# The fourth z product of a two-layer hybrid backbone set beside the last turns of the delta stage

## The chip, the cores and the metric

One core of one Trainium2 chip. The metric is the time of one execution in microseconds on the device; three runs of the kernel before took 2471.72, 2473.12 and 2473.44 us, median 2473.12. TensorE multiplies matrices, VectorE and ScalarE work elementwise, GpSimd multiplies masks, SyncE issues the DMAs. Each engine runs its own instructions in order and waits on semaphores that the others raise.

## The reference

Two layers over 256 latent and 256 context tokens of width 1024, all in float32:

```
h += 1/2 gate1 * SwiGLU(mod1(RMSNorm(h)))
p  = mod2(RMSNorm(h)) @ w_in        # gMLP, q k v (3 x 512), z (512), a b, attention, gates
h += gate2 * W_o(sum_b sigmoid(g_b) * P_b(branch_b))      # b: gMLP, DeltaNet, attention
h += 1/2 gate3 * SwiGLU(mod3(RMSNorm(h)))
```

The DeltaNet branch runs in two directions over all tokens. A recurrence over chunks multiplies a state; per chunk the reference inverts a triangle:

```
q, k, v = silu(conv5(qkv)); q, k normalised
decay   = exp(gam[i] - gam[j]) for i >= j          # gam: running sum of log decays
m       = strict lower part of (beta k) k^T * decay
t_inv   = (I + m)^-1;  u = t_inv (beta v);  w = t_inv (beta k exp(gam))
v_new = u - w s;  o = (q exp(gam)) s + (q k^T * decay) v_new;  s = s exp(g_last) + ... v_new
branch  = rms_norm(o) * silu(z)
```

In the second layer only the 256 latent tokens are needed behind the mixing, so q, z, gates and outputs have 256 columns there.

## The kernel before

Features lie on the 128 partitions and tokens on the columns, 512 wide. Weights come from HBM in panels of 1 MB through a ring of three. Each panel has two halves; ScalarE rounds a half (`round_half`, L999, w_hi), VectorE subtracts to get the rest (`rest_of_half`, L2208, w_lo), and TensorE multiplies three times (high by high, low by high, high by low; `split_matmul`, L1571). There are three buffers for halves: a half is rounded when the half three before is used (`half_used`), and the panel's place in the ring is free when its second w_lo is done. `splits.upto`, `splits.half` and `splits.past` say where in ScalarE's and in VectorE's own order a half is made. `std` makes one product of 128 output features: eight chunks of three matmuls, into one of four banks in turn (`bank_of`, by the product's number). If it is given a generator (`within`), it takes one piece of it after each chunk.

**First norm** (layer 0). Eight panels of 1 MB carry the first modulations. In TensorE's loop of `first_products` a pass q multiplies panel q (L1664), turns the one before (L1674), and from the fourth pass on multiplies chunk q - 3 of the first two weight halves. `weights.both()`, which waits for both halves of w_lo, stands in pass 2. ScalarE and VectorE make one half in each of their first two passes.

**Delta stage.** Twelve q, k and v products go through a convolution on VectorE (L2628) and a Silu on ScalarE. Then come four z products; behind each, TensorE turns one head's keys and values to tokens (`turn`, L1898), and ScalarE keeps them (`keep_keys` L1292, `keep_values` L1300) and takes Silu of z (L1317). Behind the four, TensorE waits for all keys and values, makes decay rows for both directions (`decay`) and the grams k k^T, and four steps j follow.

A step takes one tile of 128 tokens (two chunks) per direction d. VectorE masks the decay rows (`decays`, L2720), multiplies the gram by them (L2737) and by beta (L2740), makes the first X from it (L2742 by the level's mask, L2745 plus identity, L2750 the transpose), and keeps a corner block (L2758). ScalarE takes exponentials (L1369, L1372) and copies each even step's gram to where z product 3's weights lay (`keep_gram`, L1378), for the odd step to use. Five levels n double the inverted block: GpSimd masks (L966), TensorE's `first_half` makes Y, ScalarE copies it (L1409), `second_half` makes X Y, VectorE subtracts (L2765) and transposes (L2769). Directions 0 and 1 alternate. Work of the step's neighbours stands beside the levels in TensorE's order (`beside_level`): outputs of the step before at level 1, `key_query` of even steps at 2, `keyed` at 3, decay rows of the next step at 5, direction 0's between the level's first and second halves, direction 1's behind them. VectorE has scores (L2714), new states (L2681, L2685) and keyed values (L2694) behind its levels. The matmuls of all these helpers are recorded at L1951.

Behind z product 3 both engines also make the two halves of the first merge panel, ahead of the steps.

## Time and profile before

| what | value |
|---|---|
| profiled execution | 2464.47 us, its span 2462.7 us |
| TensorE matmul busy | 2379.8 us, 97% |
| VectorE, ScalarE, GpSimd busy | 1459.8, 950.3, 136.4 us |
| chain that ended last | TensorE 90%, VectorE 4%, ScalarE 3%, issue 2%, DMA 1% |
| matmuls of the delta helpers (L1951) in that chain | 7% |
| delta stage from the z products to the first gate product | about 664 to 814 us and 2003 to 2139 us |
| mean granted TensorE clock | 0.989 |

An engine's busy time is what its instructions took; small matmuls overlap, so a busy TensorE is not one at its peak. The chain is followed back from the last instruction, at each step to what released it. A wait in brackets is the idle time of the engine just before the instruction, with what ended it.

### The profile page before, as it was taken

The numbers are of one execution on the slowest core, as the hardware profiler recorded it, in microseconds if no ns is written. First come the engines' busy times: TensorE is split into PE (matmuls) and PEld (weight loads), VectorE is DVE, ScalarE is ACT, GpSimd is POOL, SyncE is SP. The second block draws the span as 40 slices with busy tenths as digits, with TensorE's granted clock in tenths as the row PEclk, the third lists the DMA queues.
The fourth block names the chain that finished last, engine by engine and source line by source line (L and its number), as shares of the span: only waits on it lengthen the run. The fifth ranks groups of instructions, "written<-read, shape, count | busy, mean of one in ns | idle before, by whom it ended". The sixth has DMA issues, their size and how long they took to land.

```text
span 2462.7 us, 37725 instructions
## 1 busy us (share of the span) xinstructions
PE 2379.8 (97%) x15740; PEld 2015.9 (82%) x15740; DVE 1459.8 (59%) x2273; ACT 950.3 (39%) x1552; POOL 136.4 (6%) x170
## 2 busy tenths in 40 slices
PE   6999999999989999999999999999999988999999
PEld 4888888867878888888888888888887778898999
DVE  6877666346668466587655553333354668667655
ACT  4322223356554422242222232222244764544543
POOL 0000000003034000000000000000000204200000
PEclk8999999999999999999999999999999999999999
DMA  7545443211210143335554432222322220044554
GB/s 295 209 183 192 173 156 116 103 35 52 86 36 3 52 154 137 120 120 205 188 197 169 160 113 89 103 98 91 110 101 83 98 90 3 19 174 174 184 189 171
DMA packets 44664, 309.68 MB, mean 126 GB/s; under 512 B 5072, under 2 KB 6224, under 8 KB 7632
## 3 DMA queue, kind: packets, MB, share of 16 engines
q1 hardware_dynamic: 44208, 306.00, 34.1%
q8 instruction: 126, 2.06, 0.3%
q10 hardware_dynamic: 288, 1.27, 0.2%
q14 instruction: 42, 0.34, 0.0%
HBM read 306.20 MB, written 1.05 MB: 125 GB/s over the span
## 4 chain that ended last, share of the span: by engine, by line
PE 90%; DVE 4%; ACT 3%; issue 2%; DMA 1%; SPq 0%; DVEq 0%; ACTq 0%
PE bank L1571 76%; PE bank L1951 7%; PE bank L1564 2%; PE bank L1864 1%; PE bank L1887 1%; DVE u_lo L2256 1%; DMA first_panels<-in_wts 1%; DVE w_lo L2208 1%; PE bank L1583 1%; ACT w_hi L999 1%; PE bank L1873 1%; PE bank L1805 1%; DVE sq L2248 0%; PE bank L1664 0%; PE bank L1595 0%
## 5 line engine op out<-in xcount | busy, mean ns | idle before, releaser
L2208 DVE TENSOR_TENSOR w_lo<-ring,w_hi 128x1024 fp32r<-128x1024 f32 x420 | 510.6, 1224 | 665.6 <-ACT w_hi L999 660.7
L1571 PE MATMUL bank<-u_hi,w_hi 128*128 128x512 f32 (+1 forms) x2272 | 813.5, 358 | 20.8 <-DVE u_lo L2256 12.1
L1571 PE MATMUL bank<-u_hi,w_lo 128*128 128x512 f32 (+1 forms) x2272 | 802.2, 353 | 0.0
L1571 PE MATMUL bank<-u_lo,w_hi 128*128 128x512 f32 (+1 forms) x2272 | 802.0, 353 | 0.0
L999 ACT ACTIVATE w_hi<-ring 128x1024 fp32r<-128x1024 f32 x420 | 443.3, 1059 | 817.7 <-PE bank L1571 802.8
L1571 PEld LDWEIGHTS bank<-u_hi,w_hi 128*128 128x128 f32 x2272 | 430.2, 189 | 89.7 <-issue 16.1
L1571 PEld LDWEIGHTS bank<-u_lo,w_hi 128*128 128x128 f32 x2272 | 430.2, 189 | 59.2
L1571 PEld LDWEIGHTS bank<-u_hi,w_lo 128*128 128x128 f32 x2272 | 430.5, 189 | 57.3
L1571 PE MATMUL bank<-hidden_hi,w_hi 128*128 128x512 f32 (+1 forms) x722 | 258.1, 357 | 0.0
L1571 PE MATMUL bank<-hidden_hi,w_lo 128*128 128x512 f32 (+1 forms) x722 | 257.4, 356 | 0.0
L1571 PE MATMUL bank<-hidden_lo,w_hi 128*128 128x512 f32 (+1 forms) x722 | 257.3, 356 | 0.0
L1951 PE MATMUL bank<-work 64*64 64x64 f32 (+1 forms) x3472 | 189.1, 235 | 21.5 <-DVE work L2750 9.7
L1951 PEld LDWEIGHTS bank<-work 64*64 64x64 f32 (+1 forms) x3472 | 169.0, 147 | 37.7 <-issue 12.7
L1571 PEld LDWEIGHTS bank<-hidden_hi,w_hi 128*128 128x128 f32 x722 | 135.7, 188 | 21.5 <-issue 1.6
L1571 PEld LDWEIGHTS bank<-hidden_lo,w_hi 128*128 128x128 f32 x722 | 135.7, 188 | 19.9
L1571 PEld LDWEIGHTS bank<-hidden_hi,w_lo 128*128 128x128 f32 x722 | 135.7, 188 | 19.7
L947 POOL TENSOR_TENSOR work<-work,small 128x512 f32<-128x512 f32 (+1 forms) x48 | 42.8, 897 | 1690.4 <-DVE small L2601 1690.2
L2189 DVE SCALAR_TENSOR_TENSOR ada_sum<-ring,cond,ada_sum 128x1024 f32<-128x1024 f32 x98 | 125.5, 1281 | 0.6
L1050 ACT ACTIVATE hidden_hi<-sg 128x512 fp32r<-128x512 f32 (+1 forms) x88 | 49.9, 579 | 146.7 <-DVE sg L2334 146.7
L2334 DVE TENSOR_TENSOR sg<-sg,bank 128x512 f32<-128x512 f32 (+1 forms) x88 | 53.2, 617 | 64.2 <-PE bank L1571 64.2
L1057 ACT ACTIVATE sg<-bank 128x512 f32<-128x512 f32 (+1 forms) x88 | 46.7, 536 | 114.9 <-PE bank L1571 114.9
L2189 DVE SCALAR_TENSOR_TENSOR rt<-ring,cond,rt 128x1024 f32<-128x1024 f32 x70 | 89.6, 1280 | 0.0
(257 smaller groups left out, 2465.0 us busy)
## 6 DMA issues: line engine op xcount, KB each, us to landing
ring<-in_wts SPq DMA_DIRECT2D x280, 1024.0 KB, 4.8
first_panels<-in_wts SPq DMA_DIRECT2D x8, 1024.0 KB, 5.7
h<-in_x SPq DMA_DIRECT2D x8, 256.0 KB, 4.7
par<-in_par ACTq DMA_DIRECT2D x2, 620.0 KB, 3.8
out<-h SPq DMA_DIRECT2D x8, 128.0 KB, 3.5
cst<-in_cst SPq DMA_DIRECT2D x1, 724.0 KB, 6.9
mod_par<-in_mod SPq DMA_DIRECT2D x1, 96.0 KB, 5.5
cond<-in_c SPq DMA_DIRECT2D x1, 8.0 KB, 1.9
```

What stands on the lines that cost most here:

```text
L947: pool.tensor_tensor(some, some, ri[:, a % 4:a % 4 + 1].to_broadcast([P, keys.stop]), ALU.mult).then_inc(att_scaled, 1)
L999: act.activation(w_hi[:, b % HALVES, :], half_source(n % RING, part), ACT.Copy).then_inc(weights_rounded, 1)
L1050: act.activation(h_hi[:, 2 * i + c, 0:w], sg[:, c, 0:w], ACT.Copy).then_inc(hidden_rounded, 1)
L1057: act.activation(sg[:, c, 0:w], bank[(q0 + c) % 4][:, 0:w], ACT.Silu).then_inc(drained["a"], 1)
L1564: last = weights.used(pe.matmul(out, lhsT, rhs, start=n == 0, stop=n == len(parts) - 1))
L1571: last = weights.used(pe.matmul(out, lhs[a], rhs[b], start=start and n == 0, stop=stop and n == 2))
L1583: last = pe.matmul(bank[7 - unit % 2][32 * j:32 * j + 32, 0:256], C("pick")[:, 32 * s:32 * s + 32], total[:, j, :], start=s == 0, stop=s = ...
L1805: last = pe.transpose(bank[4 + n % 2][0:QK, hd * P:(hd + 1) * P], tile[:, at:at + QK], ident)
L1951: return pe.matmul(out, lhsT, rhs, start=start, stop=stop)
L2189: last = stt(total, panel[:, kk, :, :], cond[:, k, s:s + 1], total, ALU.mult, ALU.add)
L2208: tt(w_lo[:, b % HALVES, :], half_source(n % RING, part), w_hi[:, b % HALVES, :].bitcast(F32), ALU.subtract).then_inc(panel_left[n % RING] ...
L2334: tt(sg[:, c, 0:w], sg[:, c, 0:w], bank[(q0 + 2 + c) % 4][:, 0:w], ALU.mult).then_inc(drained["v"], 1)
```

## The change

- z product 3 is made behind the third turns with a generator: the last two turns, the decay rows of step 0 and its two grams lie between its chunks. Its bank is the one of z product 0; the first state's product waits for its drain. ScalarE takes its Silu in step 0, ahead of the gram copies.
- z product 2's halves are asked for one product earlier; VectorE makes the merge panel's halves at level 3 of steps 0 and 1, ScalarE ahead of step 0. VectorE masks the first decay rows before it inverts the key norms.
- Work beside a level stands behind the second halves for both directions, except at level 5.
- Key-query products move to level 1 in step 0, scores to level 2 there; the next step's decay rows are made at levels 4, 3 and 5 of steps 0, 1 and 2.
- VectorE tells GpSimd of the step's matrix behind the addition of the identity instead of ahead of the first mask.
- In the first norm both halves of the first weights are made ahead of the loop, and TensorE waits for them a pass later.

```diff
+QUERY_LEVEL = {0: 1, 2: 2}
+SCORE_LEVEL = (2, 2, 3, 2)
+DECAY_LEVEL = (4, 3, 5)
...
+        def bank_number(key):
+            return (number[key] + (1 if key[1:] == ("z", 3) else 0)) % 4
         def bank_of(key):
-            return bank[number[key] % 4]
+            return bank[bank_number(key)]
...
-                    if q < 2:
+                    if q == 0:
+                        splits.half()
                         splits.half()
...
                 def z_silu(c):
-                    if c == 1:
+                    if c == 0:
+                        splits.half()
+                    elif c == 1:
                         splits.upto(START[l, "z"] + 2)
-                    elif c == 3:
-                        splits.upto(START[l, "z"] + 3)
...
-                z_silu(3)
                 keep_keys(3)
                 keep_values(3)
...
                 act.wait_ge(factors_ready, l + 1)
+                splits.upto(START[l, "z"] + 3)
                 for j in range(4):
...
+                    if j == 0:
+                        z_silu(3)
                     if j % 2 == 0:
                         for d in range(2):
                             keep_gram(d, j)
...
-                        if n == 4 and j % 2 == 0:
+                        if j % 2 == 0 and n == SCORE_LEVEL[j] + 1:
                             for d in range(2):
                                 if queried(l, d, j):
                                     keep_scores(d, j)
...
             def free_bank(key):
                 q = number[key]
-                if q >= 4:
+                if key[1:] == ("z", 3):
+                    wait_drained(pe, (key[0], "z", 0))
+                elif q >= 4:
                     wait_drained(pe, q - 4)
...
-                    if q == 2:
+                    if q == 3:
                         both = weights.both()
...
-                for i in range(4):
-                    std([(l, "z", i)], w, u, None, 0, key_sums() if i == 0 else None)
+                def turn_keys(i):
                     pe.wait_ge(keys_kept, 4 * l + i)
                     turn(bank[5], kT[:, i, :]).then_inc(keys_turned, 1)
+                def turn_values(i):
                     pe.wait_ge(conv_silu, 12 * l + 9 + i)
                     pe.wait_ge(values_kept, 4 * l + i)
                     turn(bank[6], vT[:, i % 2, :]).then_inc(values_turned, 1)
-                pe.wait_ge(keys_rooted, l + 1)
-                pe.wait_ge(keys_kept, 4 * (l + 1))
-                pe.wait_ge(values_kept, 4 * (l + 1))
-                pe.wait_ge(gamma_read, l + 1)
+                for i in range(3):
+                    std([(l, "z", i)], w, u, None, 0, key_sums() if i == 0 else None)
+                    turn_keys(i)
+                    turn_values(i)
...
                     elif d == 0:
-                        wait_drained(pe, (l, "z", 3))
+                        wait_drained(pe, (l, "z", 2))
...
                 def state(d, j):
+                    if d == j == 0:
+                        wait_drained(pe, (l, "z", 3))
...
-                for d in range(2):
-                    decay(d, 0)
+                def key_grams(d, j):
+                    if l or j:
+                        pe.wait_ge(y_kept[d], (l * 4 + j) * LEVELS)
+                    each(lambda hd, c, t: mm(TWO[d][:, c], kT[:, hd, t], kT[:, hd, t]), d, j).then_inc(kk_made[d], 1)
+                def first_step():
+                    yield
+                    turn_keys(3)
+                    yield
+                    turn_values(3)
+                    yield
+                    pe.wait_ge(gamma_read, l + 1)
+                    decay(0, 0)
+                    decay(1, 0)
+                    yield
+                    pe.wait_ge(keys_rooted, l + 1)
+                    pe.wait_ge(keys_kept, 4 * (l + 1))
+                    key_grams(0, 0)
+                    yield
+                    pe.wait_ge(values_kept, 4 * (l + 1))
+                    key_grams(1, 0)
+                    while True:
+                        yield
+                std([(l, "z", 3)], w, u, None, 0, first_step())
...
-                        elif n == 2 and j % 2 == 0 and queried(l, d, j):
+                        elif j % 2 == 0 and n == QUERY_LEVEL[j] and queried(l, d, j):
                             key_query(d, j)
                         elif n == 3 and j:
                             keyed(d, j)
-                        elif n == LEVELS - 1 and j < 3:
+                        if j < 3 and n == DECAY_LEVEL[j]:
                             decay(d, j + 1)
...
-                        beside_level(n, 0)
+                        if n == LEVELS - 1:
+                            beside_level(n, 0)
                         for d in range(2):
                             second_half(n, d)
-                        beside_level(n, 1)
+                        for d in range(1 if n == LEVELS - 1 else 0, 2):
+                            beside_level(n, d)
...
+                splits.half()
+                splits.half()
                 for q in range(DC + 1):
                     if q < DC:
                         modulated(q)
                         scaled(q)
-                    if q < 2:
-                        splits.half()
...
                     if c == 10:
-                        splits.upto(START[l, "z"] + 2)
-                splits.upto(START[l, "z"] + 3)
-                dve.wait_ge(keys_rooted, l + 1)
...
-                dve.wait_ge(keys_kept, 4 * (l + 1))
-                dve.wait_ge(values_kept, 4 * (l + 1))
+                        splits.half()
+                splits.upto(START[l, "z"] + 2)
...
                 for d in range(2):
                     decays(d, 0)
+                dve.wait_ge(keys_rooted, l + 1)
...
-                        tt(mt[:, d, :, :], mt[:, d, :, :], per_head(betas(d, j), BLOCK), ALU.mult).then_inc(mt_ready[d], 1)
-                        dve.wait_ge(mt_ready[d], it + 1)
+                        step(tt(mt[:, d, :, :], mt[:, d, :, :], per_head(betas(d, j), BLOCK), ALU.mult))
+                        step.wait()
...
-                        step(tt(XT[:, d, :, :], XT[:, d, :, :],
-                                C("ident_block").unsqueeze(1).to_broadcast([P, HEADS, BLOCK]), ALU.add))
-                        step.wait()
+                        tt(XT[:, d, :, :], XT[:, d, :, :],
+                           C("ident_block").unsqueeze(1).to_broadcast([P, HEADS, BLOCK]), ALU.add).then_inc(mt_ready[d], 1)
+                        dve.wait_ge(mt_ready[d], it + 1)
...
+                        if j < 2 and n == 3:
+                            splits.half()
...
-                        if n == (2 if j % 2 else 3):
+                        if n == SCORE_LEVEL[j]:
                             for d in range(2):
                                 if queried(l, d, j):
                                     scores(d, j)
```

## Rows read from the trace of the kernel before

**Rows 1.** Waits of TensorE over the span: line and releaser, us in total, times, longest.
```profile
PE bank L1571 <- DVE w_lo L2208: 7.9, 9, 2.8
...
PE bank L1951 <- DVE work L2750: 9.7, 4, 3.1
...
PE bank L1951 <- ACT work L1300: 4.4, 2, 2.9
```

**Rows 2.** Timeline of TensorE, first norm: start, us, engine, line, op, [idle before <- releaser].
```profile
22.29 1.93 PE L1664 MATMUL bank<-first_panels,cond 128*32 128x256 f32 x16 [0.85 <-DMA first_panels<-in_wts]
24.15 1.02 PE L1674 MATMUL bank<-cst,first_parts 128*128 128x2 f32 x4
27.71 1.93 PE L1664 MATMUL bank<-first_panels,cond 128*32 128x256 f32 x16 [2.55 <-DVE w_lo L2208]
```

**Rows 3.** Timeline of VectorE, the same stretch.
```profile
16.91 3.35 DVE L2404 RECIPROCAL first_root<-first_root 128x512 f32<-128x512 f32 x1 [3.01 <-ACT first_root L1099]
...
22.74 1.22 DVE L2208 TENSOR_TENSOR w_lo<-ring,w_hi 128x1024 fp32r<-128x1024 f32 x1
```

**Rows 4.** Stretches: us, busy of PE, PEld, DVE, ACT, POOL, granted clock, DMA share, GB/s.
```profile
20.00:30.00 10.00, 6.60 (x58) 3.41 (x51) 5.73 (x13) 3.82 (x8) 0.00 (x0) 0.59 0.98 393
703.00:706.00 3.00, 2.51 (x48) 2.54 (x48) 2.03 (x4) 0.38 (x1) 2.91 (x4) 0.50 0.02 5
```

**Rows 5.** Chain that ended last, by time: start, us, what.
```profile
30.59 2.77 PE bank L1571 x6
...
679.86 5.74 PE bank L1571 x24
```

**Rows 6.** Timeline of TensorE, layer 0, from the last z product to level 1.
```profile
694.28 1.08 PE L1951 MATMUL bank<-gamma_rows,row_of 96*128 96x128 f32 x8 [1.48 <-ACT work L1300]
695.20 2.00 PE L1951 MATMUL bank<-work 128*128 128x128 f32 x16
700.34 0.68 PE L1951 MATMUL bank<-work 64*64 64x64 f32 x16 [3.14 <-DVE work L2750]
703.49 0.80 PE L1951 MATMUL bank<-work 64*64 64x64 f32 x10 [2.47 <-DVE work L2750]
```

**Rows 7.** Timeline of ScalarE, layer 1, z products.
```profile
2012.44 1.28 ACT L1287 ACT_TABLE_LOAD   x1
2013.74 0.63 ACT L1287 ACTIVATE work<-work 128x512 f32<-128x512 f32 x1
2014.27 1.99 ACT L999 ACTIVATE w_hi<-ring 128x1024 fp32r<-128x1024 f32 x2
...
2016.43 0.58 ACT L1292 ACTIVATE work<-bank 128x512 f32<-128x512 f32 x1
2016.90 1.14 ACT L1300 ACTIVATE work<-bank,small 128x128 f32<-128x128 f32 x4
```

**Rows 8.** Timeline of TensorE, layer 1, behind the last z product.
```profile
2027.07 1.08 PE L1951 MATMUL bank<-gamma_rows,row_of 96*128 96x128 f32 x8 [2.95 <-ACT work L1300]
...
2033.12 1.12 PE L1951 MATMUL bank<-work 64*64 64x64 f32 x16 [2.12 <-DVE work L2750]
2036.27 1.02 PE L1951 MATMUL bank<-work 64*64 64x64 f32 x14 [2.02 <-DVE work L2750]
```

**Rows 9.** Chain that ended last, layer 0, step 1, level 2: between its two halves.
```profile
734.30 0.02 issue
```

**Rows 10.** Timeline of TensorE, layer 0, step 2, start of level 5.
```profile
774.31 1.47 PE L1951 MATMUL bank<-work 64*64 64x64 f32 x32 [0.61 <-DVE work L2765]
```

**Rows 11.** Timeline of VectorE, layer 0, step 1, levels 4 to 5.
```profile
743.77 1.08 DVE L2694 SCALAR_TENSOR_TENSOR work<-bank,small,work 128x128 f32<-128x128 f32 x4
744.83 1.13 DVE L2720 SCALAR_TENSOR_TENSOR work<-bank,small,cst 128x128 f32<-128x128 f32 x4
```

**Rows 12.** Groups by line, delta stage of layer 0: count, busy us, mean ns, idle before.
```profile
L2745 DVE TENSOR_TENSOR work<-work,cst 128x256 f32<-128x256 f32 x8 | 6.6, 831 | 0.3
...
L2742 DVE TENSOR_TENSOR work<-work,cst 128x256 f32<-128x256 f32 x8 | 3.4, 425 | 0.3
```

More of the change, by code:

```diff
@@ L2053, in beside_level @@
                             keyed(d, j)
-                        elif n == LEVELS - 1 and j < 3:
+                        if j < 3 and n == DECAY_LEVEL[j]:
                             decay(d, j + 1)
-                    for d in range(2 if j % 2 == 0 else 0):
-                        if it:
-                            pe.wait_ge(y_kept[d], it * LEVELS)
-                        each(lambda hd, c, t: mm(TWO[d][:, c], kT[:, hd, t], kT[:, hd, t]), d, j).then_inc(kk_made[d], 1)
+                    if j == 2:
+                        for d in range(2):
+                            key_grams(d, j)
                     if j:
@@ L2654, in _ @@
                     if c == 10:
-                        splits.upto(START[l, "z"] + 2)
-                splits.upto(START[l, "z"] + 3)
-                dve.wait_ge(keys_rooted, l + 1)
-                step(dve.reciprocal(inverse, key_norm))
-                step.wait()
-                steps_of = beta.rearrange("p t (d c) -> p t d c", d=2)
-                for _ in range(2):
-                    step(tt(steps_of, steps_of, inverse.unsqueeze(2).to_broadcast([P, 4, 2, HEADS]), ALU.mult))
-                    step.wait()
-                dve.wait_ge(keys_kept, 4 * (l + 1))
-                dve.wait_ge(values_kept, 4 * (l + 1))
+                        splits.half()
+                splits.upto(START[l, "z"] + 2)
                 FRESH, STATE = DELTA_BANKS[l]
@@ L2725, in _ @@
                     decays(d, 0)
+                dve.wait_ge(keys_rooted, l + 1)
+                step(dve.reciprocal(inverse, key_norm))
+                step.wait()
+                steps_of = beta.rearrange("p t (d c) -> p t d c", d=2)
+                for _ in range(2):
+                    step(tt(steps_of, steps_of, inverse.unsqueeze(2).to_broadcast([P, 4, 2, HEADS]), ALU.mult))
+                    step.wait()
+                dve.wait_ge(keys_kept, 4 * (l + 1))
+                dve.wait_ge(values_kept, 4 * (l + 1))
                 for j in range(4):
@@ L2739, in _ @@
                         dve.wait_ge(kk_read[d], 2 * it + 1)
-                        tt(mt[:, d, :, :], mt[:, d, :, :], per_head(betas(d, j), BLOCK), ALU.mult).then_inc(mt_ready[d], 1)
-                        dve.wait_ge(mt_ready[d], it + 1)
+                        step(tt(mt[:, d, :, :], mt[:, d, :, :], per_head(betas(d, j), BLOCK), ALU.mult))
+                        step.wait()
                         step(tt(XT[:, d, :, :], mt[:, d, :, :],
@@ L2744, in _ @@
                         step.wait()
-                        step(tt(XT[:, d, :, :], XT[:, d, :, :],
-                                C("ident_block").unsqueeze(1).to_broadcast([P, HEADS, BLOCK]), ALU.add))
-                        step.wait()
+                        tt(XT[:, d, :, :], XT[:, d, :, :],
+                           C("ident_block").unsqueeze(1).to_broadcast([P, HEADS, BLOCK]), ALU.add).then_inc(mt_ready[d], 1)
+                        dve.wait_ge(mt_ready[d], it + 1)
                         if it:
```

## The prediction

> **What bounds the kernel now.** I read the page's busy shares first: TensorE is at 97% and the chain that ended last is 90% TensorE's own, so time can only come out of TensorE's idle stretches, of stretches at its lower clock, or of work taken off its path. Then the waits of TensorE by releaser: three lines are what this change touches in the mixing stage [rows 1]: 9.7 us behind the transposes of L2750, 7.9 us behind w_lo (0.3 and 2.8 of it ahead of z products), 4.4 us behind the value copies of L1300; a fourth, in the first norm, is 2.55 us [rows 2]. Last the timelines of three stretches: 20 to 37 us, and the start of the delta stage in each layer. The reader is to see there that TensorE's queue holds a wait at its head while work that depends on nothing late (the fourth z product) has already been spent.
>
> The sum is made in the profiled execution: span 2462.7 us, 2464.47 us with what lies around it. The runs shown have a median of 2473.12 us, 8.65 us more; I take the difference over unchanged.
>
> **First norm.** After the third panel's products (from 22.29) and a turn TensorE is done at 25.17 and waits to 27.71 for the second half of w_lo, because `weights.both()` stands ahead of the fourth panel's products [rows 2]. Behind the change both halves are rounded before the loop: VectorE's two subtractions of 1.22 us [rows 3] follow the reciprocal, which ends at 20.26, and end at about 22.7. The first modulation moves from 21.5 to 22.7, its scaled chunk to 24.0; the second modulation waits for TensorE until 25.2 in any case, so the 1.2 us is covered. On ScalarE the second w_hi ends near 20.4, before the next bank is there at 20.9. The next panel follows the one that ended the wait at 22.29 by 1 MB at 393 GB/s [rows 4], 2.7 us, and is there at 25.0. So the 2.55 us go: **-2.5 us**. Ends: 0 if the panel is late by as much; -3.5 if the lower clock, at which the first six 512-column matmuls took 2.77 us where 24 take 5.74 in layer 0 [rows 5], also ends a panel earlier.
>
> **Layer 0, fourth z product.** Before, z product 3 runs bare, then TensorE waits 1.48 us for L1300, does decay rows (1.08) and grams (2.00), waits 3.14, runs the first half of level 1 for direction 0 at 700.34 and waits 2.47 to 703.49 for direction 1 [rows 6]. One bare z product is the 5.74 us of rows 5, 0.72 per chunk. Now: the wait of 0.30 us ahead of z product 2 goes (its half is asked for one product earlier), and z product 3 starts at about 685.7. In it lie two turns (0.5 each), two decays and two grams: 5.7 + 1.0 + 1.1 + 2.0 = 9.8, end 695.5. The six new waits inside stand at the head of TensorE's queue, with the rest of the product behind them; the copies that they ask for are ScalarE's (0.58 and 1.14 us a product [rows 7]) and are done about one chunk ahead here.
> What is late next is ScalarE. From the last value copy (690.0): table load 1.28, exponentials of both directions until the masked rows of direction 1 (692.3) plus 1.1, small factors 0.8: 694.2. Then what the change puts ahead of the first gram copy: two w_hi of the merge (1.99), a table load back to Silu (1.28), z product 3's Silu and two gram copies (0.5 each) [rows 7]: 698.5 for the first copy, 699.0 for the second. VectorE, from 693.0 with 3.15 us a direction before (the distance of 700.34 and 703.49) and 0.4 less now, is ready at 698.4 and GpSimd's mask at 698.9. So the first half of direction 1 starts at 699.3 instead of 703.49: **-4.2 us**. Ends: -2 if the waits in the product cost 2 us; -7 if ScalarE's tail overlaps with VectorE's better than I lay it out.
>
> **Layer 1.** The same with halved products (256 columns). Before: 2.84 us of the 7.9 for w_lo ahead of z product 2, then 2.95, 2.12 and 2.02 us [rows 8]. Now z product 2 follows at 2013.6, z product 3 starts at 2017.5; its chunks are 0.375 us, so ScalarE's copies set it: keep of keys 2 at 2018.4, of values 2 at 2019.4, and it ends near 2025.1. No query gains here at step 0, so ScalarE's tail is 1.1 us shorter: gram copies at 2028.8 and 2029.3, mask at 2029.6, direction 1 at 2029.7 instead of 2036.27: **-6.6 us**. Ends: -4 and -8.5.
>
> **The clock.** The idle stretches before were followed by a fall of the granted clock to 0.50 (1.2 GHz) over layer 0's first level [rows 4]; in layer 1 the first group takes 1.12 us where its twin at 700.34 took 0.68 [rows 6, 8]. Behind the change TensorE still idles 3.2 us (layer 0) and 3.7 us (layer 1) between the product's end and the first level, so I take the fall as it was: **0**. If it stays at 2.4 GHz, about five groups of 16 small matmuls take 0.68 instead of 1.12 us; they overlap, so I count 0.3 each, -1.5 a layer. If it lasts twice as long: +1.5.
>
> **Beside work in one run.** Per level TensorE's instructions are the same. Where nothing stands between first and second halves, it waits 0.02 us for the copies [rows 9]; that is the new price of a level with beside work, 0 to 0.1. In exchange VectorE's chain starts earlier in the level. It pays at step 2: there scores and keyed values (VectorE) make level 5 wait 0.61 us [rows 10], and with both halves ahead of the run that slack is there: **-0.6 us a layer**, ends 0 and -0.9.
>
> **Decay rows, scores and merge halves in the steps.** Before, the rows (2 x 0.55 us of issue) stand in level 5, where VectorE is the late one: at step 1 it does keyed values (1.08) and masks the next rows (1.13, to 745.96 [rows 11]) before level 5's X; the rows cost nearly nothing there. At level 3 (step 1) they lie on TensorE's path, 1.2 us, and level 5 gives back 0.2: +1.0 a layer. At step 0 they cover the merge half (1.22 us, up to 2.4 if GpSimd doubles it as it doubles L2745 [rows 12]) and the scores come a level earlier: +0.5. Step 2 keeps level 5. Sum **+1.5 us a layer**, ends 0 and +3. The w_lo of the merge that stood on VectorE ahead of the delta stage is in the -4.2 and -6.6.
>
> **GpSimd's first mask.** Beside the mask L2745 takes 0.83 us against 0.42 of its twin L2742 [rows 12]. Moved behind it, 0.4 us of VectorE's time goes per direction, but the mask (0.7 to 0.9) now ends later than the transpose (0.45), so direction 1 gains only direction 0's part, and at odd steps the next product reads two SBUF operands beside the mask. Step 0 is in the sums above, step 2 waits for ScalarE: **-0.4 us a layer**, ends +0.5 and -0.8.
>
> Sum: -2.5 - 4.2 - 6.6 + 2 x (-0.6 + 1.5 - 0.4) = -12.3. Profiled execution 2452.2; the runs **2460.8 us**.
>
> **A rule against it.** The change adds a switch of tables to Silu and one back to Exp in each layer. The row shows 1.28 us, and what stands behind it starts 0.02 us after [rows 7]. The Trainium skill ("ScalarE: Activation LUTs", What ACT_TABLE_LOAD costs) has a drain beside the load, about 2.66 us a switch; by that the four switches would cost 5.5 us more and the time would be 2466.3. The trace speaks against it.
>
> **Rivals.**
> 1. The clock does not fall: -3.0 more, 2457.8. For it: the idle stretch is shorter than the 3.14 + 2.47 and 2.95 + 2.12 + 2.02 of before. Against: it is still one piece. 17%.
> 2. A switch of tables costs twice its row when it stands between dependent work: four times 1.28, 2465.9. Against: the load of rows 7 starts ahead of the wait. 11%.
> 3. The gain is not in the first level: ScalarE's copies hold z product 3 so long that the first level starts when it did, and only the first norm (-2.5), the w_lo waits (-3.1) and the steps (+1.0) remain: 2468.5, no change by measure. For it: layer 1's chunks are short and every one waits for ScalarE. It needs 4.2 us more on ScalarE in each layer. 15%.
> 4. Slower: the turns, rows and grams thin out z product 3, the clock falls already in it and stays through step 0. Price by rows 5: a 512-column matmul 0.46 instead of 0.24 us, 24 of them 5.3; turns, rows and grams (4.1 us) by the same ratio 1.9, 3.7; 24 groups of step 0 at 0.3, 7.2: 16.2 in layer 0, 13.6 in layer 1 with its halved product: +17.5 in all, 2490.6. The sign turns once the low stretches cost over 12.3 us, two fifths of that. For it: grams and turns already stand behind the bare product before. Against: TensorE has no gap in there, and 700.34's group still ran at 0.68 us, behind the first gap of 3.14 [rows 6]. 4%.
> That the change does not do what it says is in 3: the product moves, but what waits behind it is ScalarE.
>
> **How the numbers follow.** Forecast 53%, with 2457 to 2465 from the ends above. Measured runs differ by 0.07%; 0.2%, about what can be told from no change, is 4.9 us, so faster means under 2468.2. Faster: the forecast, rivals 1 and 2, and a third of rival 3, 0.53 + 0.17 + 0.11 + 0.05 = 0.86, less 0.06 where the forecast's ends add up the wrong way (0.04 of it no change, 0.02 slower): 0.80. Same 0.10 + 0.04, slower 0.04 + 0.02. The range takes in rivals 1 and 2 and half of 3: 2455 to 2469.5.
>
> **What would show it.** Right: no wait at L1664 for w_lo near 25 us; z product 3 of about 9.8 and 7.5 us with turns, rows and grams in it; first level of layer 0 released by ScalarE's L1378 gram copy, some 4 us sooner; no 0.61 us wait at step 2's level 5; L2745 at 0.42. Wrong: gaps inside z product 3, the first level's wait still at VectorE's transposes, step 1 not longer by about 1 us, or levels with beside work longer than the sum of their matmuls.

## The result, and the profile after

The changed kernel took 2450.52 us (median of 5 runs, 2450.02 to 2454.03) against 2473.0 (5 runs, 2471.72 to 2473.44): ratio 0.9917, 95% interval 0.9904 to 0.9931, or -20.5 us by it. The forecast was 2460.8, with 2455.0 to 2469.5 as the range: right in direction, wrong in size. The traces differ by less: span 2448.2 against 2462.7, -14.5 us. The other 8 us stand between the runs of the kernel before and its own profiled execution (2473.12 against 2464.47); the changed kernel has no such distance (2450.52 against 2450.02). In two later comparisons, on two chips, the ratio was 0.9949 both times (-12.6 us), which is that of the forecast, 2460.8 / 2473.12 = 0.9950. (In the second of them one run of either kernel, of 4777.6 and 5748.33 us, fell into a slow state and is left out below.)

Where the 14.5 us of the traces arise, by the start of the same instruction in the timeline of either (us):

| instruction | before | after | difference |
|---|---|---|---|
| first matmul | 14.04 | 13.50 | -0.54 |
| fourth panel's products, first norm | 27.71 | 25.97 | -1.74 |
| last chunk's turns, first norm | 46.28 | 45.76 | -0.52 |
| z product 2, layer 0 | 679.86 | 676.45 | -3.41 |
| level 1, direction 1, layer 0 | 703.49 | 696.66 | -6.83 |
| gate products, layer 0 | 814.30 | 807.65 | -6.65 |
| z product 2, layer 1 | 2016.62 | 2006.93 | -9.69 |
| level 1, direction 1, layer 1 | 2036.27 | 2023.26 | -13.01 |
| gate products, layer 1 | 2138.81 | 2125.20 | -13.61 |
| last matmul | 2459.74 | 2445.30 | -14.44 |

Between 46 and 680 us 0.55 came with the wait ahead of z product 2 that went (0.30 us by its row), and 2.33 is a stretch at 1.2 GHz that the trace of before has and that of after has not. The windows of before, then of after (us; busy PE, PEld, DVE, ACT, POOL; granted clock; DMA share; GB/s):

```profile
414.00:421.00 7.00, 6.87 (x31) 6.74 (x32) 4.16 (x12) 3.03 (x7) 0.00 (x0) 0.52 0.07 29
```

```profile
414.00:421.00 7.00, 6.50 (x55) 6.28 (x54) 5.64 (x16) 3.79 (x9) 0.00 (x0) 1.00 0.00 1
```

The change touches nothing there, and copies of the changed kernel have the stretch again: such falls come and go between executions of one program. No edit touches what lies behind the last gate products either (0.83 us), and the first matmul starts at 12.9 to 14.5 us in the sixteen traces, in no order of the kernels (0.54 here). So I count 3.7 of the 14.5 us as chance.

The waits of TensorE over the span of after, the answer to [rows 1]:

```profile
PE bank L1963 <- ACT products_kept L1385: 9.1, 4, 4.3
PE bank L1583 <- DVE w_lo L2247: 4.9, 7, 2.0
PE bank L1963 <- DVE work L2804: 4.6, 9, 0.6
```

The 9.7 us behind VectorE's transposes and the 4.4 behind the value copies are gone, and w_lo has lost two of its nine waits (3.0 us). In exchange ScalarE's gram copy takes 9.1 (1.1 before), and the waits for VectorE's subtraction of a level, 2.4 us in four before, are 4.6 in nine.

The timeline of TensorE, first norm [rows 2], and of ScalarE near its end:

```profile
22.12 1.93 PE L1676 MATMUL bank<-first_panels,cond 128*32 128x256 f32 x16
23.98 1.01 PE L1686 MATMUL bank<-cst,first_parts 128*128 128x2 f32 x4
25.97 0.66 PE L1676 MATMUL bank<-first_panels,cond 128*32 128x256 f32 x4 [0.97 <-DMA first_panels<-in_wts]
...
45.76 0.61 PE L1686 MATMUL bank<-cst,first_parts 128*128 128x2 f32 x4 [1.69 <-ACT first_parts L1097]
```

```profile
44.38 1.06 ACT L1006 ACTIVATE w_hi<-ring 128x1024 fp32r<-128x1024 f32 x1 [2.58 <-DMA ring<-in_wts]
45.34 0.37 ACT L1097 ACTIVATE first_parts<-bank 128x256 f32<-128x256 f32 x1
```

The wait for w_lo is gone; a late panel takes its place (0.97 us), and at the end ScalarE's w_hi of the next panel, itself waiting for its transfer, stands in front of the last chunk's copy and so holds TensorE for 1.69 us.

The first step of the delta stage. TensorE in layer 0, then in layer 1 [rows 6, 8]; then ScalarE, VectorE and GpSimd of layer 0:

```profile
691.73 0.40 PE L1583 MATMUL bank<-u_lo,w_hi 128*128 128x512 f32 x1
695.78 2.50 PE L1963 MATMUL bank<-work 64*64 64x64 f32 x42 [3.65 <-ACT products_kept L1385]
...
2017.78 0.28 PE L1583 MATMUL bank<-u_lo,w_hi 128*128 128x256 f32 x1
2022.38 1.87 PE L1963 MATMUL bank<-work 64*64 64x64 f32 x30 [4.32 <-ACT products_kept L1385]
```

```profile
691.23 2.00 ACT L1006 ACTIVATE w_hi<-ring 128x1024 fp32r<-128x1024 f32 x2
693.26 1.28 ACT L1325 ACT_TABLE_LOAD   x1
694.55 0.60 ACT L1325 ACTIVATE sq<-bank 128x512 f32<-128x512 f32 x1
695.04 1.08 ACT L1385 ACTIVATE products_kept<-bank 128x512 f32<-128x512 f32 x2
```

```profile
695.00 0.45 DVE L2789 STREAM_TRANSPOSE work<-work 128x256 f32<-128x256 f32 x1
```

```profile
692.30 0.72 POOL L973 TENSOR_TENSOR work<-work,cst 128x256 f32<-128x256 f32 x1 [97.64 <-DVE work L2784]
695.04 2.51 POOL L973 TENSOR_TENSOR work<-work,cst 128x256 f32<-128x256 f32 x3 [2.02 <-DVE work L2784]
```

This is the layout of the forecast: two w_hi, a table load, the Silu, and only then the two gram copies, the first ending at 695.6, where direction 0 starts at 695.78 with its mask done at 693.0 and its transpose before. Behind the load the Silu starts 0.01 us later, so the switch costs its row.

Step 2, level 5 of layer 0 [rows 10], and VectorE's masked row [rows 12, line L2745 of before]:

```profile
769.48 0.66 PE L1963 MATMUL bank<-gamma_rows,row_of 96*128 96x128 f32 x4
770.07 1.14 PE L1963 MATMUL bank<-work 64*64 64x64 f32 x31
```

```profile
L2784 DVE TENSOR_TENSOR work<-work,cst 128x256 f32<-128x256 f32 x8 | 3.4, 425 | 0.3
```

The wait of 0.61 us is gone, and the row takes 0.425 us instead of 0.831.

### The profile page after: what moved, and what is told of

Same layout as the page of the kernel before. It is cut to its first block, busy times and chain, and to the rows that moved or that the text cites. A ratio compares the mean times of both kernels' runs of the same rounds, so it can differ in the third digit from the quotient of the medians.

```text
span 2448.2 us, 37726 instructions
## 1 busy us (share of the span) xinstructions
PE 2373.4 (97%) x15740; PEld 2009.5 (82%) x15740; DVE 1456.4 (59%) x2273; ACT 955.9 (39%) x1556; POOL 133.2 (5%) x170
## 4 chain that ended last, share of the span: by engine, by line
PE 88%; DVE 5%; ACT 3%; issue 1%; DMA 1%; SPq 0%; POOL 0%; DVEq 0%; ACTq 0%
PE bank L1583 76%; PE bank L1963 5%; PE bank L1576 2%; PE bank L1876 1%; DMA first_panels<-in_wts 1%; PE bank L1899 1%; DVE u_lo L2295 1%; ACT w_hi L1006 1%; PE bank L1595 1%; PE bank L1885 1%; DVE sq L2287 1%; PE bank L1817 1%; DVE work L2804 0%; DVE w_lo L2247 0%; DMA ring<-in_wts 0%
## 5 line engine op out<-in xcount | busy, mean ns | idle before, releaser
L1583 PE MATMUL bank<-u_hi,w_hi 128*128 128x512 f32 (+1 forms) x2272 | 812.7, 358 | 18.2 <-DVE u_lo L2295 12.6
```

The source lines that it names most:

```text
L1583: last = weights.used(pe.matmul(out, lhs[a], rhs[b], start=start and n == 0, stop=stop and n == 2))
```

## The experiments

Each stage is read from the trace of an experiment too: the time of a step between the same two groups of TensorE repeats within 0.03 us from one execution to the next where the clock is whole. The time of a step is taken from the group of direction 1 behind the five levels (that of the corner block) back to the same group of the step before; step 0 from direction 1 of level 1. The stage runs from that group of level 1 to the gate products: 110.99 and 101.94 us in after. (The 96.2 and 86.9 us of three expectations are not the distance of these groups; only differences are compared with them.)

**The first norm's part undone in the changed kernel, and alone in the kernel before** (a_norm_old, b_norm_new).

```diff
 ScalarE, VectorE:
-                    if q == 0:
-                        splits.half()
-                        splits.half()
+                    if q < 2:
+                        splits.half()
 TensorE:
-                    if q == 3:
+                    if q == 2:
                         both = weights.both()
```

> The changed kernel with the first norm's part undone (one w_lo half per chunk, the products of the first two chunks asked for one chunk earlier). Theory A, the traces are right: the first norm's gain was given back by 46 us, where both traces stand 0.5 us apart as they did at the start, so undoing it costs 0 to 0.5 us: 2450.5 to 2451. Theory B: the 8.65 us by which the timed runs of the kernel before lie over its profiled execution come from this stretch, and undoing the part brings them back: 2458 to 2461. My prediction's step said 2.5: 2453.

> The kernel before with the first norm's part alone. Theory A: 2472.5 to 2473 in the timed runs, whatever its own profiled execution shows. Theory B: 2463 to 2465. My prediction's step: 2470.5.

Measured: a_norm_old 2454.21 (5 runs, 2452.14 to 2461.05), b_norm_new 2466.17 (11 runs, 2460.55 to 2473.01; ratio 1.0005, 0.9992 to 1.0018). Theory B falls: undoing the part brings no 8 us back. The kernel before, beside them, took 2461.63 to 2473.27 in 22 runs, median 2465.2: its runs spread by 11.6 us, which three runs within 1.7 us had not shown. What the part is worth the timed runs can't tell; the traces of all experiments say more. From the first matmul to the last chunk's turns it takes 31.7 to 34.7 us in five executions of the old form (mean 32.4) and 28.7 to 32.8 in eleven of the new (mean 30.3): -2.1 us on average, -1.5 without the longest of the old ones, and the two ranges overlap. The profile of after is, with 32.26, among the two longest of the new form: theory A took one execution for the rule.

**z product 3 bare again** (a_z3_bare).

```diff
-                std([(l, "z", 3)], w, u, None, 0, first_step())
+                std([(l, "z", 3)], w, u, None, 0)
+                turn_keys(3)
+                turn_values(3)
...
+                decay(0, 0)
+                decay(1, 0)
...
+                key_grams(0, 0)
+                key_grams(1, 0)
```

> The changed kernel with z product 3 run bare and the last turns, the decay rows and the grams behind it. By my steps for the first level (4.2 us less than its wait of 0.3 in layer 0, 6.6 less than 2.8 in layer 1, and ScalarE's order stays the new one) it costs 3 to 5 us a layer: 2457 to 2461. Theory C: the 8 us unexplained lie in the first step of the delta stage of the timed runs (a longer stretch at the lower clock), and come back with its idle time: 2464 to 2469.

Measured: 2458.44 (11 runs, 2454.92 to 2466.52), as my steps had it; theory C falls. In the trace level 1, counted from z product 2, starts 3.4 us later in layer 0, and 1.3 in layer 1. So laying the work beside the product carries nearly all of layer 0's gain; in layer 1 it carries 1.3 of 6.4, and 3.1 are the w_lo ahead of z product 2. The remaining 2.0 I put down to the order of ScalarE and VectorE, which this run keeps: before, ScalarE made two w_hi and a Silu of z (2023.04 to 2025.35 us) ahead of the last copies of keys and values, for which TensorE waited 2.95 us. No run takes that order alone. The 2.3 us between the two directions stay gone.

Its profiled execution (2463.73) shows the surplus. Windows of TensorE (us, busy and count, granted clock, DMA share, GB/s), of it and then of after:

```profile
2310.00:2330.00 20.00, 20.00 (x172) 1.00 0.45 169
2400.00:2420.00 20.00, 20.00 (x172) 1.00 0.53 185
```

```profile
2310.00:2330.00 20.00, 20.00 (x179) 1.00 0.57 211
2400.00:2420.00 20.00, 20.00 (x179) 1.00 0.59 216
```

Groups of its stretch from 2310 to 2440 us (count, busy us, mean ns, idle before), then of the same stretch of after:

```profile
L1583 PE MATMUL bank<-u_hi,w_lo 128*128 128x256 f32 x247 | 69.4, 281 | 0.0
...
L2237 DVE TENSOR_TENSOR w_lo<-ring,w_hi 128x1024 fp32r<-128x1024 f32 x47 | 57.6, 1225 | 57.5 <-ACT w_hi L1006 57.5
L1006 ACT ACTIVATE w_hi<-ring 128x1024 fp32r<-128x1024 f32 x48 | 50.8, 1058 | 48.5 <-PE bank L1583 48.5
```

```profile
L1583 PE MATMUL bank<-u_hi,w_lo 128*128 128x256 f32 x223 | 61.5, 276 | 0.0
...
L2247 DVE TENSOR_TENSOR w_lo<-ring,w_hi 128x1024 fp32r<-128x1024 f32 x49 | 60.0, 1225 | 54.3 <-ACT w_hi L1006 54.0
L1006 ACT ACTIVATE w_hi<-ring 128x1024 fp32r<-128x1024 f32 x50 | 53.0, 1060 | 48.7 <-PE bank L1583 48.7
```

The matmuls have the same shapes, none waits, the granted clock reads 1.00, and yet they are 4% fewer in the same time, while VectorE's and ScalarE's instructions keep their length. From 2301.3 us to the last matmul it takes 157.7 us; the same matmuls take 151.75 in after. That is 6.0 of the 8.8 us by which this execution lies over the fastest of its kernel.

**The old order of the steps** (a_steps_old), **the rows' level alone** (a_decay5) **and the run of beside work alone** (a_scatter). The remark behind a line names the runs that have its edit; the others leave it as in after.

```diff
-QUERY_LEVEL = {0: 1, 2: 2}           # a_steps_old
-SCORE_LEVEL = (2, 2, 3, 2)           # a_steps_old
-DECAY_LEVEL = (4, 3, 5)              # a_steps_old, a_decay5
+QUERY_LEVEL = {0: 2, 2: 2}
+SCORE_LEVEL = (3, 2, 3, 2)
+DECAY_LEVEL = (5, 5, 5)
...
-                        if n == LEVELS - 1:      # a_steps_old, a_scatter
-                            beside_level(n, 0)
+                        beside_level(n, 0)
                         for d in range(2):
                             second_half(n, d)
-                        for d in range(1 if n == LEVELS - 1 else 0, 2):
-                            beside_level(n, d)
+                        beside_level(n, 1)
```

> The changed kernel with the steps' order of before: decay rows at level 5 of every step, queries at level 2, scores of step 0 at level 3, one half of the beside work ahead of the second halves. By my steps (beside work in one run -0.6, rows and scores +1.5 a layer) it is 1.8 us faster: 2448.7. By the traces, in which the time from the first level to the gate products is 0.2 us longer in layer 0 and 0.6 shorter in layer 1, it is the same within 0.5 us. Theory C2: the unexplained 8 us come from here: 2458.

> The changed kernel with the decay rows at level 5 of every step. By my prediction the rows at levels 4 and 3 lie on TensorE's path and cost about 1 us a layer: the stage from the first level's second group to the gate products, 96.2 us in layer 0 and 86.9 in layer 1, gets 1 us shorter. Rival: with the merge's halves on VectorE at level 3 of steps 0 and 1, it is VectorE that the rows have to cover, and rows at level 5 make it 1 to 2 us longer.

> The changed kernel with one half of each level's beside work ahead of the second halves, as before; levels of queries, scores and rows stay new. My step gave the run of both -0.6 us a layer: the stage from the first level's second group to the gate products, 96.2 us in layer 0 and 86.9 in layer 1, gets 0.6 longer, with the 0.6 us wait at level 5 of step 2 back. Rival: the 1.3 to 1.4 us a layer that the old order of the steps costs beyond the rows' level is all in this: 1.3 longer.

Measured: 2457.14 (6 runs, 2452.62 to 2461.6); 2454.86 and 2459.7 (one each). By step, us, layer 0 / layer 1 (marked * where the trace has more of the lower clock than after in that step):

| step | before | after | a_steps_old | a_decay5 | a_scatter |
|---|---|---|---|---|---|
| 0 | 18.04 / 15.37 | 18.66 / 15.43 | 19.32 / 15.65 | 18.95* / 15.66 | 19.05* / 16.16* |
| 1 | 26.30 / 24.26 | 27.00 / 24.65 | 27.22 / 24.44 | 27.11 / 23.93 | 28.35 / 24.74 |
| 2 | 31.58 / 28.01 | 30.87 / 27.39 | 31.57 / 28.01 | 30.95 / 27.33 | 33.28* / 29.66* |
| 3 | 27.20 / 27.20 | 26.76 / 26.76 | 26.98 / 26.98 | 26.76 / 26.76 | 26.98 / 26.98 |

Step 2 in one run: -0.7 and -0.6, as forecast, and scattered the wait is back (step 2 of a_scatter is longer still because of its clock). TensorE at its level 5 in a_scatter:

```profile
770.25 1.47 PE L1963 MATMUL bank<-work 64*64 64x64 f32 x32 [0.61 <-DVE work L2802]
```

Step 3 gains 0.2 by the run too, and step 1 of layer 0 1.35, which I had not seen: together about 2.3 us in layer 0 and 0.9 in layer 1, more than the 0.6 that I had put, and in layer 0 more than the rival's 1.3. The rows at level 3 of step 1, for which I had put 1.0 a layer, cost 0.7 in layer 1 and nothing in layer 0; at level 4 of step 0 they give 0.2 to 0.3. a_steps_old is slower than both kernels in the stage of layer 0 (1.8 us over after, 2.0 over before). The merge's halves on VectorE have no cover there: each stands ahead of a level's subtraction for which TensorE then waits. Before, which makes them ahead of the steps, has no wait for a subtraction over 0.2 us in these two steps. VectorE's two halves, then TensorE's two waits in a_steps_old:

```profile
706.86 1.32 DVE L2245 TENSOR_TENSOR w_lo<-ring,w_hi 128x1024 fp32r<-128x1024 f32 x1
734.18 1.38 DVE L2245 TENSOR_TENSOR w_lo<-ring,w_hi 128x1024 fp32r<-128x1024 f32 x1
```

```profile
709.85 1.35 PE L1963 MATMUL bank<-work 64*64 64x64 f32 x28 [1.41 <-DVE work L2802]
737.07 1.14 PE L1963 MATMUL bank<-work 64*64 64x64 f32 x21 [1.30 <-DVE work L2802]
```

No run takes the halves out. By its time alone a_steps_old would bear out theory C2 (2458), but not by its trace: the two stages are 1.8 and 0.8 us over after, and 5.3 lie between them, where its clock is at 1.2 GHz for 23.9 us against 10.2 in after. In before the stages are within 0.6 us of after, so the unexplained 8 us are not there.

**GpSimd's first mask early** (a_mask_early).

```diff
-                        step(tt(mt[:, d, :, :], mt[:, d, :, :], per_head(betas(d, j), BLOCK), ALU.mult))
-                        step.wait()
+                        tt(mt[:, d, :, :], mt[:, d, :, :], per_head(betas(d, j), BLOCK), ALU.mult).then_inc(mt_ready[d], 1)
+                        dve.wait_ge(mt_ready[d], it + 1)
...
-                           C("ident_block").unsqueeze(1).to_broadcast([P, HEADS, BLOCK]), ALU.add).then_inc(mt_ready[d], 1)
-                        dve.wait_ge(mt_ready[d], it + 1)
+                                C("ident_block").unsqueeze(1).to_broadcast([P, HEADS, BLOCK]), ALU.add))
+                        step.wait()
```

> The changed kernel with GpSimd's first mask released a step earlier, beside VectorE's mask, as before. My step: 0.4 us a layer longer, with the masked row of VectorE at 0.83 instead of 0.42 us. Rival: the mask is what the first half waits for, its early start gives back what VectorE loses, and the stage keeps its 96.2 and 86.9 us within 0.1.

Measured: 2454.28. VectorE's groups in the delta stage of layer 0 (count, busy us, mean ns, idle before):

```profile
L2784 DVE TENSOR_TENSOR work<-work,cst 128x256 f32<-128x256 f32 x8 | 6.7, 833 | 0.3
...
L2781 DVE TENSOR_TENSOR work<-work,cst 128x256 f32<-128x256 f32 x8 | 3.4, 426 | 0.3
```

Steps 0 to 3 of layer 0 take 18.74, 27.22, 30.87 and 26.97 us: 0.5 more, nearly all in the odd steps and none in step 2; the odd steps of layer 1 lose 0.2 each too. The forecast step (-0.4) holds, by one execution. In after the moved masks lie beside other rows instead: the corner block's (L2797) take 0.72 us on average against 0.65 here, and the gram's of odd steps (L2776) 0.48 against 0.41.

**ScalarE's gram copies first** (a_gram_first).

```diff
-                splits.upto(START[l, "z"] + 3)
...
-                    if j == 0:
-                        z_silu(3)
+                    if j == 0:
+                        wait_product(act, (l, "z", 3))
                     if j % 2 == 0:
                         for d in range(2):
                             keep_gram(d, j)
+                    if j == 0:
+                        z_silu(3)
...
+                        if j == 0 and n < 3:
+                            splits.half()
```

> The changed kernel with ScalarE's order at the first step turned: the two gram copies as soon as z product 3 is done, then z product 3's Silu, and the two w_hi of the merge behind the copies of levels 1 and 2. My reading: the late one of the first level is ScalarE's gram copy (3.7 us of wait); with it early the last one is VectorE's transpose and GpSimd's mask of direction 1, at 695.45 and 695.77 where the group now starts at 696.66: 0.9 us a layer, 1.8 us in all, and the first group of direction 0 over 2 us sooner. Rival: the Silu's table and the w_hi then hold the copies of level 1 or 2 as long: 0.

Measured: 2454.51 (6 runs, 2450.5 to 2460.05), the changed kernel beside it 2453.46: no difference that the runs can tell. TensorE in layer 0 of its trace:

```profile
694.66 0.68 PE L1966 MATMUL bank<-work 64*64 64x64 f32 x16 [0.94 <-POOL work L973]
697.41 0.90 PE L1966 MATMUL bank<-work 64*64 64x64 f32 x11 [2.07 <-POOL work L973]
```

The next late one is GpSimd's mask, as I read it; counted from z product 2, direction 1 starts 0.8 us sooner in layer 0, as expected (0.9), and only 0.2 in layer 1. Step 0 then takes 0.5 and 0.8 us longer, in both layers with about 1 and 3 us more at 1.2 GHz than after has, so the copies and the clock are not told apart. The rival's number holds, as the time is given back within the step; its mechanism is not shown.

**Both kernels again** (a_copy, b_copy, b_copy2, b_copy3; no edit).

> The changed kernel itself, beside the kernel before on one chip. Theory D: matmuls run 3.9% slower, at a granted clock of 1.00, for a stretch of changing length in the last 290 us of any of these kernels (172 instead of 179 of 256 columns in 20 us in one trace), and the first comparison's runs of the kernel before had it to the end while its profiled execution and the changed kernel's runs had little of it. Then the changed kernel spreads here over 2450 to 2461 as its variants did, its fastest run is 11 to 13 us under the fastest of before (2461.6 so far), and the medians lie 11 to 14 apart. Theory E: the change itself keeps the chip at the full pace; its runs stay within 2450 to 2454 and the medians lie 14 or more apart.

> The kernel before itself, for a second profiled execution and more runs. Theory D: its timed runs spread over 2461 to 2474 with no gap between, and the profiled execution's time over 2461.6 is 3.7 us for each 100 us in which 256-column matmuls start 118 instead of 113.5 ns apart, plus 1.4 to 2.8 us for each stretch at 1.2 GHz that the first profile did not have. Theory F: the surplus lies elsewhere (a late weight transfer, a wait), and then the trace shows idle TensorE.

> The kernel before again, for its profiled execution. Theory D: whatever it takes over 2461.6 us is found in the last 290 us as 256-column matmuls 118 instead of 113.5 ns apart, at 3.7 us for each 100 us, and in stretches at 1.2 GHz; all of the delta stages is as in the first profile. Theory F: idle TensorE.

> The kernel before a fourth time, for a further profiled execution: as the one before it.

Measured: a_copy 2453.46 (6 runs, 2452.14 to 2464.9) against 2467.95 (17 runs, 2461.49 to 2477.81): 0.9949 (0.9930 to 0.9969). b_copy 2467.35 (12 runs, 2464.77 to 2477.57), b_copy2 2464.75 (8, 2464.2 to 2475.09), b_copy3 2465.23 (8, 2462.74 to 2471.82). Theory E falls: the changed kernel has runs 10 us over its fastest too. Theory D's spread is there, but its distances are missed by little: the fastest runs lie 9.4 us apart (11 to 13 expected), the medians 14.5 (11 to 14). Traces of before have the slower matmuls too, for a shorter stretch: those from 2165 to 2220 us take 55.05 us in before and in b_copy, and 53.49 in b_copy2. The three profiled executions of before came out at 2464.7 to 2465.4; none lies more than 4.2 us over the fastest run of all, so for its runs above these the place of the surplus is not shown.

**A second full comparison, and a version with two edits** (a_copy2, a_best).

```diff
-                    if q == DC - 2:              # a_best, ScalarE, first norm
+                    if q == DC - 1:
                         splits.half()
...
-DECAY_LEVEL = (4, 3, 5)                          # a_best, now by layer
+DECAY_LEVEL = ((4, 3, 5), (4, 5, 5))
```

> The changed kernel once more beside the kernel before. Theory D (the surplus comes and goes in both): fastest runs 2450 to 2452.5 and 2461 to 2462.5, medians 11 to 15 us apart, both spreading 8 us or more. Theory E (the changed kernel is rid of it): its runs stay within 4 us of their fastest, medians 16 or more apart.

> The changed kernel with two edits: ScalarE's w_hi of the panel behind the first norm stands behind the last chunk's copy and its second last u_hi, and the decay rows of layer 1's step 1 go back to level 5. If that w_hi took part of the first norm's gain, the wait of 1.4 to 1.7 us for the last chunk's copy, which three traces show, is gone whenever the transfer lands, worth 0 to 1.7; layer 1's step 1 takes 23.9 instead of 24.65 us, -0.7. Together 0.7 to 2.4 us under the changed kernel, at the edge of what the timed runs can tell. Rival: the wait only moves to the next chunk's u_hi and u_lo: -0.7 alone.

Measured: a_copy2 2451.83 (5 runs, 2449.29 to 2462.9) against 2466.87 (10 runs, 2462.76 to 2477.29): 0.9949 (0.9930 to 0.9968). a_best 2451.47 (6 runs, 2448.6 to 2458.18): 0.9945 (0.9929 to 0.9961), under the changed kernel by less than the intervals tell. Layer 1's step 1 took 24.06 instead of 24.65 us. Whether the first norm's wait is cured stays open: the panel came early here, and ScalarE did not wait for it.

## Why the prediction was wrong, and where it was right

**The step that failed** is the anchor, the value from which the change was counted: "The runs shown have a median of 2473.12 us, 8.65 us more; I take the difference over unchanged." It took 8.65 us as part of any run, and the 0.07% between three runs as the measure's width. The changed kernel's runs lie 0.5 us over their profiled execution, not 8.65: that is 8.15 of the 10.3 us by which the forecast missed; the other 2.15 are the profiled execution, forecast at 2452.2 and measured at 2450.02.

Over four later occasions the kernel before took 2461.2 to 2477.8 us in 92 runs, median 2465.85, 1.4 over its first profiled execution; 10 of the 92 reach the 2471.7 that all five of the first comparison do. The changed kernel in 11 runs: 2449.3 to 2464.9, median 2452.97. That is 12.9 us less (in the two comparisons that have both kernels the medians lie 14.5 and 15.0 apart, and the intervals of their ratios reach from -7.7 to -17.3 us), and 2452.97 stands beside the 2452.2 that the prediction gave for a profiled execution. The change was forecast at -12.3, inside these intervals. What kept the first five runs of before so high is open; the largest surplus that a trace shows (a_z3_bare) is matmuls at a slower pace in the last 160 us, and I did not catch a run of before above 2466 in a trace.

**The terms of the sum**, forecast and traced:

- First norm, -2.5: the wait went; over eleven executions against five -2.1, in the profile of after 0. The panels come when they come, and ScalarE's next w_hi can wait in front of a copy; I had neither.
- Layer 0's first step, -4.2: -0.55 ahead of z product 2, -3.42 to direction 1, together -3.97. z product 3 is 9.35 us (9.8), and the releaser is the gram copy, as laid out.
- Layer 1's, -6.6: -3.09 ahead of z product 2 and -3.32 to direction 1, together -6.41. The product is 7.0 us (7.5).
- The clock, 0: it falls again at level 1 of both layers, for 6.8 us in layer 0 as before, but in layer 1 for 3.4 instead of 10.2. What that is worth lies within the step times of layer 1 and was not parted from them. Rival 1, in which it does not fall, is out.
- Beside work in one run, -0.6 a layer: -0.7 and -0.6 in step 2, and 0.2 in step 3 and 1.35 in step 1 of layer 0 that I had not counted.
- Rows, scores and merge halves, +1.5 a layer: too much. The stage from direction 1 of level 1 to the gate products went from 110.81 to 110.99 and from 102.54 to 101.94 us, where all my step terms made it +0.5 a layer. Step 1 is 0.7 and 0.4 us longer, not 1.0: in layer 0 the run of beside work covers part of the merge half there (1.35 us by a_scatter).
- GpSimd's mask, -0.4: -0.5 in layer 0.

With the mean of the first norm the traced terms make -2.1 - 4.0 - 6.4 - 0.4 = -12.9 (the last is both stages, GpSimd's mask included), against -12.3. The two profiled executions alone make -10.8 by these terms, as the first norm gives nothing there; that 2452.2 came so near to 2450.02 is in part luck, the 3.7 us of chance above. Rivals 2 (a switch at twice its row: 0.01 us behind the load), 3 (ScalarE holds the first level where it was) and 4 (the clock falls within z product 3: its last matmul is 0.40 us long, where one at 1.2 GHz, at 31.45 us in before, is 0.63) fall by these rows. Not shown by a run is how much of layer 1's gain is each edit of ScalarE's and VectorE's order.

## What to carry to other kernels

Before a few tenths of a per cent are forecast, look at how far a kernel's own runs lie from its profiled execution and from each other: three runs close together say nothing of the spread between occasions, and a distance between profile and runs is not to be carried over to the changed kernel. Where TensorE's queue holds a run of waits, keep the work that depends on nothing late to put them in; then lay out the engine that is late next in its own order, as its last instructions (here w_hi, table, Silu ahead of the copy asked for) are the new price. A transfer that an engine waits for stands ahead of all that is queued behind it, also of what somebody else waits for.

## What the hardware showed that I had not expected

- Matmuls can run 4% slower at a granted clock of 1.00 with no wait (172 instead of 179 of 256 columns in 20 us), seen in layer 1 alone, most of it from about 2140 us on and for stretches of changing length. VectorE and ScalarE keep their time (1225 and 1058 ns beside 1225 and 1060), so it is TensorE alone that is slower.
- Stretches at 1.2 GHz come and go between executions of one program also in places that nothing touched: 414 us has one in before and not in after, 843 us one in a_steps_old, which costs 1.6 us there (71.86 instead of 70.26), and in a_scatter about the same place has one again.
- The granted clock that a profile gives is not complete. Around 30 us matmuls of 512 columns take 0.63 us in all sixteen traces, where at full speed they take 0.40; ten traces give 0.50 for the clock there, six (after among them) give 1.00. So mean clocks, as 0.989 of before and 0.994 of after, are not to be compared, a fall is to be looked for in the length of the matmuls too, and whether the 4% above are a clock that the profile does not give stays open. A window of TensorE (us, busy and count, granted clock, DMA share, GB/s) and a matmul in it, of before and then of after:

```profile
31.00:33.00 2.00, 2.00 (x6) 0.50 1.00 401
31.45 0.63 PE L1571 MATMUL bank<-u_lo,w_hi 128*128 128x512 f32 x1
```

```profile
29.00:31.00 2.00, 2.00 (x6) 1.00 0.92 336
29.71 0.63 PE L1583 MATMUL bank<-u_lo,w_hi 128*128 128x512 f32 x1
```
